# Q, K and attention-output transposes moved from TensorE to DMA, with another spread of the filler, in an 8-core encoder block

## What was changed

The three transposes become `dma_start_transpose` calls in SyncE's queue, SBUF to SBUF: K in two calls of 128x256 for each pair of token tiles, straight into KT; Q in one call of 128x512, straight into QT; the output in one call of 128x512 into MIX, where VectorE then multiplies it by the gate in place (`gate_product`, which takes a later place in VectorE's order than the old copy). The TensorE transposes, their PSUM banks, and the copies by ScalarE and VectorE go. TensorE's filler is spread otherwise: four half groups in a block's first step, the others evenly over its other fifteen; ScalarE's evictions follow that through `after_seg`. Waits that guarded the old transposes go or move.

```diff
+def fill_end(k, s):
+    total = 8 * NSEG[k]
+    if total == 0:
+        return 0
+    return 4 + (total - 4) * s // (NST - 1)
+
+
+def after_seg(k, seg):
+    return min([s for s in range(NST) if fill_end(k, s) >= 8 * (seg + 1)] + [NST - 1]) + 1
...
+            def k_transpose(p):
+                sp.wait_ge(v_qb, p + 1)
+                for h in range(2):
+                    sp.dma_start_transpose(
+                        out=KT[:, h, p * 256:(p + 1) * 256].rearrange("p (t c) -> p t c", t=2),
+                        in_=QB[:, 2 * h:2 * h + 2, :].rearrange("p t d -> p (t d)")).then_inc(d_kt, 16)
+
+            def q_transpose(k):
+                sp.wait_ge(v_qb, NPAIR + k + 1)
+                if k == 0:
+                    sp.wait_ge(v_const, 1)
+                if k >= 2:
+                    sp.wait_ge(s_qk, NST * (k - 1))
+                sp.dma_start_transpose(out=QT[k % 2].rearrange("p (t c) -> p t c", t=4),
+                                       in_=QB[:, :, :].rearrange("p t d -> p (t d)")).then_inc(d_qt, 16)
+
+            def o_transpose(k):
+                h, qb = divmod(k, NQB)
+                sp.wait_ge(v_og, k + 1)
+                sp.dma_start_transpose(
+                    out=MIX[:, h, qb * 512:(qb + 1) * 512].rearrange("p (t c) -> p t c", t=4),
+                    in_=OGQ[:, 0, :]).then_inc(d_ot, 16)
...
-                if f >= 10 and f % 2 == 0:
-                    load_tabk((f - 6) // 2)
-            load_tabk(NPAIR - 2)
-            load_tabk(NPAIR - 1)
+                if f >= 8 and f % 2 == 0:
+                    k_transpose((f - 8) // 2)
+                    load_tabk((f - 8) // 2 + 2)
+            for p in range(NPAIR - 3, NPAIR):
+                k_transpose(p)
+                if p + 2 < NPAIR:
+                    load_tabk(p + 2)
             load_tabq(0)
-            for k in range(1, NBLK):
-                load_tabq(k)
-            sp.wait_ge(s_ga, NBLK)
-            load_xo(1)
+            q_transpose(0)
+            load_tabq(1)
+            for k in range(NBLK):
+                if k > 0:
+                    o_transpose(k - 1)
+                if k + 1 < NBLK:
+                    q_transpose(k + 1)
+                if k + 2 < NBLK:
+                    load_tabq(k + 2)
+                if k == NBLK - 2:
+                    sp.wait_ge(s_ga, NBLK)
+                    load_xo(1)
             sp.wait_ge(s_conv[GC], 32)
             load_xo(0)
             sp.wait_ge(v_mc, 32)
             sp.dma_start(out=GFIN, in_=gfin_d).then_inc(d_gfin, 16)
-            sp.wait_ge(v_og, NBLK)
+            o_transpose(NBLK - 1)
             sp.wait_ge(v_ma, NBLK)
             load_xo(2)
             for t in range(NOT - 1):
...
-            def k_transposes(p, bank):
-                pe.wait_ge(v_qb, p + 1)
-                psb = PS[:, bank, :].bitcast(BF16)
-                for i in range(4):
-                    ins = pe.transpose(out=psb[:, i * 128:(i + 1) * 128], in_=QB[:, i, :], identity=IDENT[:, :])
-                ins.then_inc(s_kt, 1)
-
-            def q_transposes(k, bank):
-                pe.wait_ge(v_qb, NPAIR + k + 1)
-                psb = PS[:, bank, :].bitcast(BF16)
-                for i in range(4):
-                    ins = pe.transpose(out=psb[:, i * 128:(i + 1) * 128], in_=QB[:, i, :], identity=IDENT[:, :])
-                ins.then_inc(s_qt, 1)
-
-            def o_transposes(k, bank):
-                pe.wait_ge(v_og, k + 1)
-                psb = PS[:, bank, :].bitcast(BF16)
-                for i in range(4):
-                    ins = pe.transpose(out=psb[:, i * 128:(i + 1) * 128], in_=OG[:, i, :], identity=IDENT[:, :])
-                ins.then_inc(s_ot, 1)
-
...
-                    pe.wait_ge(v_qt, k + 1)
+                    pe.wait_ge(d_qt, 16 * (k + 1))
                 if e >= 2:
                     pe.wait_ge(a_ex, e - 1)
                 for i in range(2):
...
-                bank, other = seg_bank(k, seg), seg_bank(k, seg + 1)
+                bank = seg_bank(k, seg)
                 if seg == 0:
                     if half == 0:
                         wait_conv_read(pe, n0 - 2)
                         if k - 1 in HALO_IN and NSLOT[k - 1] == 3:
                             wait_halo_read(pe, HALO_IN[k - 1])
-                    if half == 4 and k > 0:
-                        wait_conv_read(pe, n0 - 1)
-                        o_transposes(k - 1, other)
                     q_project(k + 1, bank, half)
                 elif seg == 1:
                     if half == 0:
-                        if k > 0:
-                            pe.wait_ge(v_ma, k)
-                        else:
-                            wait_conv_read(pe, n0 - 1)
+                        wait_conv_read(pe, n0 - 1)
                     conv_project(n0, range(2 * half, 2 * half + 2))
                 elif seg == 2:
                     if half == 0:
...
                 elif seg == 3:
                     if half == 0:
                         wait_conv_read(pe, n0)
-                    if half == 4:
-                        pe.wait_ge(v_gate, k + 2)
-                        q_transposes(k + 1, other)
                     conv_project(n0 + 1, range(2 * half, 2 * half + 2))
                 elif seg == 4:
                     if half == 0:
-                        pe.wait_ge(v_qt, k + 2)
+                        pe.wait_ge(v_gate, k + 2)
                     if half == 4 and k in HALO_IN:
                         wait_conv_read(pe, n0 + 1)
-                        conv_halo(HALO_IN[k], other, 0)
+                        conv_halo(HALO_IN[k], seg_bank(k, seg + 1), 0)
                     conv_project(n0 + 2, range(2 * half, 2 * half + 2))
                 else:
                     if half == 0:
...
                 if f + 1 < NFR:
                     if f - 1 in S1_HALO:
                         pe.wait_ge(v_halo, S1_HALO[f - 1] + 1)
-                    if f >= 6 and f % 2 == 0:
-                        pe.wait_ge(a_kt, (f - 6) // 2 + 1)
                     front_transposes(f + 1)
                 if f > 0:
                     kv_project(f)
-                if f >= 5 and f % 2 == 1:
-                    pe.wait_ge(v_ht, min(f + 2, NFR))
-                    k_transposes((f - 5) // 2, 5)
                 for n in s1_slots(f):
                     if n >= 2:
                         wait_conv_read(pe, n - 2)
...
                     conv_halo(4 * S1_HALO[f] + CX, 4, 2)
             for half in range(8):
                 q_project(0, 4, half)
-            pe.wait_ge(a_kt, NPAIR - 2)
-            k_transposes(NPAIR - 2, 5)
             wait_conv_read(pe, N1 - 4)
             conv_project(N1 - 2, range(KC))
             pe.wait_ge(v_qn, NPAIR - 1)
             pe.wait_ge(a_v, NPAIR - 1)
             for half in range(8):
                 gate_project(0, 1, half)
-            pe.wait_ge(a_kt, NPAIR - 1)
-            k_transposes(NPAIR - 1, 5)
             wait_conv_read(pe, N1 - 3)
             conv_project(N1 - 1, range(KC))
-            pe.wait_ge(v_qn, NPAIR + 1)
-            q_transposes(0, 4)
-
-            pe.wait_ge(v_gate, 1)
+
+            pe.wait_ge(d_kt, 32 * NPAIR)
             scores(0)
             for k in range(NBLK):
                 for s in range(NST):
...
                         pe.wait_ge(a_v, NPAIR)
                     if e + 1 < NSTEP:
                         scores(e + 1)
-                    for hq in range(NSEG[k] * 8 * s // NST, NSEG[k] * 8 * (s + 1) // NST):
+                    for hq in range(fill_end(k, s - 1) if s > 0 else 0, fill_end(k, s)):
                         fill(k, *divmod(hq, 8))
-                    if k == NBLK - 1 and s == 2:
-                        wait_conv_read(pe, NCONV - 2)
-                        o_transposes(k - 1, seg_bank(k, 0))
                     values(e)
 
             for t in range(NOT):
...
                     pe.wait_ge(v_mc, 32)
                 elif t == 1:
                     pe.wait_ge(v_og, NBLK)
-                    pe.wait_ge(v_ma, NBLK)
                 else:
                     pe.wait_ge(v_oa, t - 1)
                 pe.wait_ge(v_ma, NBLK - NQB + t // 4 + 1)
...
                                         start=(ec == 0), stop=(ec == KC - 1))
                     if t == NOT - 1 and db < 3:
                         ins.then_inc(s_op, 1)
-                    if t == 0 and db == 1:
-                        pe.wait_ge(v_ma, NBLK - 1)
-                        o_transposes(NBLK - 1, 7)
                 ins.then_inc(s_op, 1)
 
 
...
-                    dve.wait_ge(s_kt, NPAIR)
+                    dve.wait_ge(d_kt, 32 * NPAIR)
...
-            def qt_copy(k, bank):
-                dve.wait_ge(s_qt, k + 1)
-                dve.tensor_copy(out=QT[k % 2], in_=PS[:, bank, :].bitcast(BF16)[:, 0:512]).then_inc(v_qt, 1)
 
             def gate(k, bank):
                 dve.wait_ge(a_tga, k + 1)
...
                 ch(dve.reciprocal(out=RL[:, c:c + 4].rearrange("p (a b) -> p a b", a=2), in_=sums))
```

(38 more changed lines are left out.)

## The program it belongs to

```python
D_MODEL = 2048; BATCH = 4; SEQ = 4096; HEAD_DIM = 128
N_Q_HEADS = 8; N_KV_HEADS = 2; CONV_K = 3; GRID_W = 64

def reference(x, norm_in, w_in, q_norm, k_norm, conv_w, conv_b, w_out, norm_final):
    tables = axial_rope_tables(SEQ)
    h = x
    for layer in range(1):
        hn = rmsnorm(h, norm_in[layer])
        proj = jnp.einsum('bsd,de->bse', hn, w_in[layer])      # 2048 -> 6656 columns
        q, k, v, g_attn, cb, cc, cx, g_conv = jnp.split(proj, split_idx, axis=-1)
        attn = gqa_attention(q, k, v, q_norm[layer], k_norm[layer], tables) * jax.nn.silu(g_attn)
        conv = short_conv(cb, cc, cx, conv_w[layer], conv_b[layer]) * jax.nn.silu(g_conv)
        mixed = jnp.concatenate([attn, conv], axis=-1)
        h = h + jnp.einsum('bse,ed->bsd', mixed, w_out[layer])
    return rmsnorm(h, norm_final)
# gqa_attention: q and k are RMS-normalised per head and rotated (rotary, row and column axes),
# then softmax(q k^T / sqrt(128)) v, 4 query heads to one K/V head, no mask
# short_conv: cb * (depthwise width-3 convolution of cc * cx over positions, plus conv_b)
```

## Baseline

| | |
|---|---|
| Time, median of 3 runs | 1595.38 us (1594.69 to 1595.99) |
| Profiled execution: its own time, and the span of its slowest core | 1595.14 us, 1593.6 us |
| Spans of the 8 cores | 1590.3 to 1593.6 us |
| Granted TensorE clock of the 8 cores | 0.995 to 0.998 of full speed |
| TensorE matmul busy (share of the span) | 1523.3 us (96%) |
| ScalarE, VectorE, GpSimd busy | 816.1, 590.3, 114.9 us (51%, 37%, 7%) |
| TensorE, share of the chain that ended last | 90% |
| DMA queue of SyncE, GpSimd's queue: share of 16 engines | 14.9%, 13.2% |
| First values of one block to first values of the next (most blocks) | 32.6 us |

### One profiled run, no edit

One profiled execution on the slowest core, in us unless ns is written; L12 is line 12 of the kernel. 1 busy time (PEld: TensorE's weight loads), 2 busy tenths in 40 slices (PEclk: granted clock), 3 DMA queues, 4 the chain that ended last, 5 costly groups with the idle time before them and its releaser, 6 DMA issues.

```text
span 1593.6 us, 32571 instructions; the slowest of 8 cores (1590.3 to 1593.6 us)
## 1 busy us (share of the span) xinstructions
PE 1523.3 (96%) x12368; PEld 905.9 (57%) x12368; DVE 590.3 (37%) x1185; ACT 816.1 (51%) x1170; POOL 114.9 (7%) x172
## 2 busy tenths in 40 slices
PE   3899999999999999999999999999999999999997
PEld 1455555566566666666666666666666665444443
DVE  3676668422421333124322243123322333233333
ACT  3555454355566556655666556655566567211111
POOL 1111111100000000000000000000000001000000
PEclk9899999999999999999999999999999999999999
DMA  9744553111110211211031321121103137333433
GB/s 240 203 154 140 139 165 84 35 28 34 35 21 8 48 21 28 47 22 21 8 67 21 61 48 24 26 47 22 21 8 67 21 60 147 119 144 148 159 143 122
DMA packets 27515, 117.64 MB, mean 74 GB/s; under 512 B 3426, under 2 KB 5730, under 8 KB 19042
## 3 DMA queue, kind: packets, MB, share of 16 engines
q1 hardware_dynamic: 17428, 79.86, 14.9%
q0 software_dynamic: 9936, 35.69, 13.2%
HBM read 134.45 MB, written 16.78 MB: 95 GB/s over the span
## 4 chain that ended last, share of the span: by engine, by line
PE 90%; DVE 4%; issue 2%; DMA 2%; ACT 1%; DVEq 0%; SPq 0%; POOLq 0%; ACTq 0%; POOL 0%
PE PS L465 28%; PE PS L498 14%; PE PS L617 14%; PE PS L485 13%; PE PS L454 7%; PE PS L410 6%; PE PS L438 5%; DVE OGQ L884 2%; PE PS L390 2%; DMA MIX<-x_own 1%; DMA MIX<-gin 1%; ACT PG L745 1%; PE PS L432 1%; PE PS L425 0%; PE PS L472 0%
## 5 line engine op out<-in xcount | busy, mean ns | idle before, releaser
L745 ACT ACTIVATE PG<-PS,SMALL 128x1024 bf16<-128x1024 f32 x512 | 569.7, 1114 | 413.7 <-PE PS L485 409.8
L465 PE MATMUL PS<-HN,WR 128*128 128x512 bf16 x1792 | 451.7, 379 | 0.0
L498 PEld LDWEIGHTS PS<-V,PG 128*128 128x128 bf16 x4096 | 269.6, 97 | 122.6 <-issue 26.3
L498 PE MATMUL PS<-V,PG 128*128 128x129 bf16 x4096 | 316.5, 220 | 16.3 <-DVE OGQ L884 13.2
L465 PEld LDWEIGHTS PS<-HN,WR 128*128 128x128 bf16 x1792 | 171.6, 98 | 192.5
L617 PE MATMUL PS<-HN,MIX 128*128 128x512 bf16 x768 | 176.2, 379 | 0.0
L485 PE MATMUL PS<-QT,KT 128*128 128x512 bf16 x512 | 152.8, 381 | 1.4 <-DVE QT L867 1.4
L485 PE MATMUL PS<-OGQ,KT 128*128 128x512 bf16 x512 | 152.3, 379 | 0.0
L438 PEld LDWEIGHTS PS<-WQA,HN 128*128 128x128 bf16 x2048 | 126.8, 98 | 28.6 <-issue 0.6
L438 PE MATMUL PS<-WQA,HN 128*128 128x128 bf16 x2048 | 139.8, 220 | 0.0
L454 PE MATMUL PS<-HN,WQA 128*128 128x512 bf16 x512 | 130.3, 379 | 0.0
(11 more groups left out here) (114 smaller groups left out, 1267.3 us busy)
## 6 DMA issues: line engine op xcount, KB each, us to landing
WR<-wcv POOLq DMA_DIRECT2D x28, 512.0 KB, 5.5
MIX<-x_own SPq DMA_DIRECT2D x11, 1024.0 KB, 7.3
MIX<-x_oth SPq DMA_DIRECT2D x11, 1024.0 KB, 5.0
WQA<-x_own SPq DMA_DIRECT2D x10, 1024.0 KB, 5.1
TAB<-tabq SPq DMA_DIRECT2D x32, 256.0 KB, 2.7
HN<-wout POOLq DMA_DIRECT2D x12, 512.0 KB, 12.8
WR<-x_own SPq DMA_DIRECT2D x6, 1024.0 KB, 5.0
WQA<-x_oth SPq DMA_DIRECT2D x5, 1024.0 KB, 6.0
```

Source lines behind the costliest of these rows:

```text
L465: ins = pe.matmul(out=PS[:, conv_bank(n), :], lhsT=WC[w_home(wi)][:, kc, :], rhs=HN[:, b, kc, :], start=(kc == 0), stop=(kc == KC - 1))
L498: ins = pe.matmul(out=PS[:, 4 + qt // 2, (qt % 2) * 256:(qt % 2) * 256 + 129], lhsT=PT[e % 3][:, i, qt * 128:(qt + 1) * 128], rhs=V1[:, h ...
L745: act.activation(out=PT[e % 3], in_=PS[:, 2 * (e % 2):2 * (e % 2) + 2, :], func=AF.Exp, bias=NEGB, scale=1.0).then_inc(a_ex, 1)
```

## A guess before measuring

TensorE was taken to bound the kernel; transposes (17.6 us), normalisation waits (11.5), eviction waits (9.2) and K's copy wait (1.8) made 40 us, less 6 us of losses, so 34 us gained: 1561 us, range 1550 to 1580 us.

## Measured

Change in run time: -2.2%.

The changed kernel takes 1560.62 us (median of all four executions; the undisturbed three 1559.47 to 1561.41) where the kernel before took 1595.68 us: a ratio of 0.9779, 95% interval 0.9759 to 0.9798, so 2.2% faster. An execution at 1772.94 us, in which one die ran at a lower granted clock, is left out of the ratio, and so are such executions of the experiments.

A forecast was written before the change was run, and what follows sets the result against it.

The forecast's parts named there:

- main mechanism: TensorE, busy for 96% of the span: whatever is taken out of its queue shortens the end, unless something new makes it wait.
- small waits: Input loads stand behind K's transposes in the same queue; 2 us were kept back for new waits from this.
- The transposes themselves: On TensorE, 80 groups of four transposes (K, Q, output) go, at 0.22 us each: 17.6 us gained.
- The wait of a block's first values for the normalisation: More filler in a block's first step covers nearly all 13.2 us of TensorE's waits, last block excepted: 11.5 us gained.
- The wait of the output's transposes for a convolution eviction: Early in a block; 9.2 us go, as the wait moves to the next segment, over 2 us later.
- the landing of the transposing DMAs: Each transposing copy estimated to land in 6 us; 4 us lost at attention's start, over 10 us of slack elsewhere.
- Ahead of attention: First stage and attention's start: K's 16 transpose groups and the 1.8 us copy wait go; 4 us lost waiting for Q.
- The way to the other side: Two transposing DMAs of 18 us per block make SyncE's queue set the pace: about 1660 us; chance of slower 0.09.

## Review

### Why the prediction was right, and which of its sizes were off

The prediction was 1561 us against 1560.6 measured. Its main mechanism held: what leaves TensorE's stream shortens the end. That the number agrees so closely is in part luck, as several sizes missed in opposite directions. In attention's blocks it had 35 us of gain and no cost beyond 2 us kept back for small waits; they gained 40 us and lost 7.4 us again at one late DMA.

**The main cause.** The kernel is 2.2% faster because TensorE, on whose instruction stream the end hangs (90% of the chain before, 93% after), lost work and waits in attention's blocks: 40 us of them, of which 7.4 us were lost again at one late DMA. (Attention runs in 32 blocks; blocks 1 to 31 took 1019.6 us before, and 979.2 us on the cores that the late DMA did not hold up.) Three parts make the 40 us:

- *The transposes themselves, 13.4 us.* A group of four holds TensorE for 0.22 us, and an ordinary block has two. Eight 128x128 matmuls put back in each block, without any wait, made it 0.45 us longer again, 13.4 us in all. The prediction took 0.22 us for a group, and this is right.
- *The wait of a block's first values for the normalisation, 12.0 us in the 22 blocks where nothing else was waited for.* With the new spread of the filler alone, all transposes still on TensorE, a block of the usual length went from 32.60 to 32.03 us and the kernel from 1595.5 to 1585.3 us. The prediction said that 0.43 to 0.86 us more filler ahead would cover a wait of 0.47 us, all but in the last block; 1.3 us are left there.
- *The wait of the output's transposes for a convolution eviction, with the normalisation's ahead of it: 14.6 us in eight blocks,* beyond the transposes' own time. These are the blocks that begin while VectorE still has its longest eviction of a convolution product to do. With only the output's transposes put back on TensorE these eight were 17.2 us longer, 15.5 us of it beyond the eight groups themselves: 14.2 us of waiting, and the rest because a group of transposes directly behind such a wait takes 0.38 us of the chain in place of 0.22. The prediction gave 9.2 us to this wait.

**What was under-sized: the waits.** It took the idle time in the wait table as their price (13.2 less 1.7, and 9.2, together 20.7 us); in the blocks they were worth 26.6 us. Two things were missing. The first matmuls behind a wait also take longer. In the chain of the kernel before (start, us, what) eight value matmuls take 0.46 us in the stream, and 0.61 us directly behind the wait for the normalisation:

```profile
450.46 0.46 PE PS L498 x8
...
454.84 0.61 PE PS L498 x8
```

So each such wait cost about 0.15 us more than its idle time of 0.43 us, and 0.57 us in all by the block lengths. That TensorE's pipeline has to fill again would explain it; no run shows that. And the two waits stood in a row: what was gained at the first came back at the second in the eight blocks. With the new spread alone these stayed at 33.95 us and their wait grew from 9.2 to 14.2 us; with the DMA transposes and the old spread they took 32.15 us, and with both parts of the change 31.58 us. So the parts do not simply add up: over blocks 1 to 31 the new spread is worth 11.2 us with the transposes on TensorE, and 15.8 us with them on DMA (in the kernel's time 10.1 us, and 13 us from 1573.9 to 1560.6).

**What was wrong: the landing of the transposing DMAs.** The prediction gave each of them 6 us, with over 10 us of slack in a block, and kept 2 us for small waits. Undisturbed they land in 2.4 us, and the start of attention lost 1.4 us (4.0 us of idle time where two waits had made 2.6) in place of the 4 it had set down. But with two 512 KB loads beside them they took 6.7 to 8.4 us, and with four 13.0 and 13.8 us (slowest core); these still fitted into the slack. The last block's Q took 18.3 to 18.6 us on half of the cores, as 2 MB of output weights were being loaded and another 2 MB began before it landed. On the slowest core TensorE idled 5.7 us, and the granted clock of the next 5.6 us was 0.72, which is part of the time at each of the levels of 1.2 and 2.4 GHz; it had been 1.00 while TensorE was busy without a gap. Block 30 took 35.48 us there, and 28.12 us where the copy landed in time: 7.4 us, and the slowest core is one of these. With that load, and the one behind it, held back until Q had landed, Q landed in 2.4 us and the kernel took 1554.2 us. The step that failed is taking one landing time from the medians of plain copies, without asking what else DMA moves at that moment; the loads and their places were in the kernel before.

**Ahead of attention** the prediction had 3.5 us for K's transposes, 1.8 us for the wait for K's copy, less 4 us: 1.3 us gained, and it kept 2 us back for new small waits there. The end of block 0 came 2.3 us earlier on the slowest cores. The 1.8 us were no gain: that wait went, but TensorE's waits for the normalised input grew from 23.1 to 24.8 us, while x's loads into MIX landed in 9.8 us in place of 7.3 (medians). In the changed kernel the cores differ by 5 us here (336.9 us on core 0, 341.9 us on core 4), so the K part can't be read more finely; it was not tried alone.

**The way to the other side** (a transposing DMA of 18 us, two of them in each block, about 1660 us) came true for one copy and not as a pace: over all copies of Q on the slowest core the median is 2.6 us. Its price was too low besides: 36 us in place of 32.6 in 29 blocks adds 99 us to 1595, so about 1690 us. The Trainium skill ("Advanced Engine Details and Errata", X-Bar Transpose (TRN2)) has transposing DMAs on this chip as fast as regular ones. In the time to landing the traces agree: while little else moves, 2.4 us for a transpose of 128 KB and 2.9 us for a plain copy of 256 KB; beside the first 2 MB of output weights, 10.7 to 13.8 us for the transpose, and 10.1 to 13.1 us for the plain 256 KB copy issued right behind it. In the time that the 16 engines spend on it they do not: 10.45 MB of transposes took about 73 us of them, while the 79.86 MB of the same queue in the kernel before took 237 us, so an estimated 143 against 337 GB/s, if the plain copies kept their own time.

### What to carry to other kernels

Where one engine is nearly always busy, price what leaves its stream by its time in the chain, not by the wait table alone: add what the first matmuls behind each wait take longer (about 0.15 us here), and look for a second wait on the same producer that takes over when the first is gone. A transpose that goes from TensorE to DMA must be placed against the loads of its moment: compare its deadline with the worst landing beside the largest load in flight, on all cores, and hold such a load back if its own deadline allows. To price a part, compare the lengths of equal blocks; they showed 0.22 us where the whole time had intervals of several.

### What the runs showed of the hardware

- A transposing DMA comes in small packets. The kernel moved 10.45 MB more in 44,029 more packets, 237 bytes each on average, nearly all of them counted under 512 B. The Trainium skill ("DMA: Bandwidth & Descriptors", SDMA does more than copy) names a 256-byte tile for this transpose, and the packet count fits it: with the output's transposes alone put back on TensorE there were 17,407 packets fewer, 544 for each of those 32 copies of 128 KB, which is 512 tiles of 256 bytes and 32 more. SyncE's queue rose from 14.9% of 1593.6 us to 19.9% of 1558.3 us, so the 96 transposing DMAs took 73 us of all 16 engines, 0.8 us each, if the queue's plain copies took what they had before (90 us, reckoned in the same way, with the output weights loaded later).
- One such DMA landed in 2.4 us alone, in 6.7 to 8.4 us behind two 512 KB loads, and the last block's, behind four with four more to follow, in 10.9 to 12.4 us on four cores and in 18.3 to 18.6 us on the four others. It was one core of each pair (0 and 1, 2 and 3, and so on) that fell in either group, and the late one was always the one that issued its copy later, by 1.9 to 4.2 us (each counted from its own core's first instruction). Whether the partner's loads make the difference was not tested.
- Eight value matmuls (128x129) took 0.61 us of the chain behind a wait, and 0.46 us in the stream; four transposes of 128x128 took 0.38 and 0.22 us.
